# First attention: the next query tile's first two score steps issued inside the last two steps of a tile

**Trace summary.** One profiled execution on the slowest core, in us unless ns is written; L12 is line 12 of the kernel. 1 busy time (PEld: TensorE's weight loads), 2 busy tenths in 40 slices (PEclk: granted clock), 3 DMA queues, 4 the chain that ended last, 5 costly groups with the idle time before them and its releaser, 6 DMA issues. The chain is left out here.

```text
span 5400.4 us, 59465 instructions
## 1 busy us (share of the span) xinstructions
PE 4339.2 (80%) x19007; PEld 3127.6 (58%) x19029; DVE 2544.0 (47%) x3999; ACT 1790.8 (33%) x3689; POOL 930.2 (17%) x984
## 2 busy tenths in 40 slices
PE   6997896999989599765569999344497399999588
PEld 5885453666657488530046666244386377777466
DVE  4555996666653311239945454355433322222255
ACT  2221003888872222331034445122221011122255
POOL 0002100000001000000022121166400333333110
PEclk9998997999999799875567777677697599999799
DMA  3113302111014311242031110222243199999532
GB/s 114 64 64 92 93 11 51 26 25 23 23 66 157 132 56 66 80 115 67 12 68 24 36 22 6 59 69 81 90 165 110 53 379 367 365 367 365 204 125 94
DMA packets 246456, 592.17 MB, mean 110 GB/s; under 512 B 65363, under 2 KB 127001, under 8 KB 217421
## 3 DMA queue, kind: packets, MB, share of 16 engines
q1 hardware_dynamic: 194809, 313.01, 18.3%
q0 software_dynamic: 51552, 278.03, 14.6%
HBM read 464.01 MB, written 132.19 MB: 110 GB/s over the span
## 5 line engine op out<-in xcount | busy, mean ns | idle before, releaser
L1012 DVE TENSOR_TENSOR C_el<-C_e,C_eh 128x512 fp32r<-128x512 f32 (+1 forms) x544 | 373.3, 691 | 252.1 <-ACT C_eh L1044 249.9
L1043 ACT ACTIVATE C_e<-C_psS 128x512 f32<-128x512 f32 (+1 forms) x544 | 326.8, 601 | 148.8 <-PE C_psS L1064 117.5
L1044 ACT ACTIVATE C_eh<-C_psS 128x512 fp32r<-128x512 f32 (+1 forms) x544 | 323.4, 595 | 0.0
L656 DVE TENSOR_REDUCE B_mx<-B_ps 128x1 f32<-128x1024 f32 x256 | 296.8, 1217 | 22.4 <-PE B_ps L746 21.4
L2979 DVE COPY X_xT<-X_psT 128x512 f32<-128x512 f32 x64 | 44.3, 692 | 487.9 <-PE X_psT L2877 487.9
L337 PE MATMUL A_psG<-A_wh,A_uh 128*128 128x512 f32 (+1 forms) x656 | 252.0, 384 | 23.0 <-DVE A_late L447 7.8
L846 PE MATMUL M_ps<-M_kb,M_qb 96*128 96x512 bf16 (+2 forms) x320 | 147.3, 555 | 149.2 <-DVE M_mx L872 78.8
L1063 PE MATMUL C_psS<-C_qs,C_kh 128*128 128x512 f32 (+1 forms) x544 | 220.0, 404 | 47.8 <-DVE C_qs L991 40.9
L338 PE MATMUL A_psG<-A_wl,A_uh 128*128 128x512 f32 (+1 forms) x656 | 248.5, 379 | 0.0
L339 PE MATMUL A_psG<-A_wh,A_ul 128*128 128x512 f32 (+1 forms) x656 | 248.2, 378 | 0.0
L2888 PE MATMUL X_psG<-X_wg,X_xT 128*128 128x256 f32 x1024 | 233.7, 382 | 5.1 <-DMA X_wu<-in_w_up_e,X_ix 4.9
(11 more groups left out here) (507 smaller groups left out, 10140.4 us busy)
## 6 DMA issues: line engine op xcount, KB each, us to landing
y<-X_y SPq DMA_DIRECT2D x64, 512.0 KB, 4.3
L_xs<-xm SPq DMA_DIRECT2D x64, 256.0 KB
A_late<-in_w_in SPq DMA_DIRECT2D x8, 1152.0 KB, 5.1
A_x<-in_x SPq DMA_DIRECT2D x16, 512.0 KB, 4.6
gates<-A_late SPq DMA_DIRECT2D x16, 512.0 KB, 2.7
C_qq<-hT POOLq DMA_DIRECT2D x32, 256.0 KB
O_mixed<-attn SPq DMA_DIRECT2D x32, 256.0 KB, 3.8
O_gt<-gates SPq DMA_DIRECT2D x16, 512.0 KB, 4.6
```

What stands on the lines that cost most here:

```text
L656: nc.vector.reduce_max(mx[:, u // 2, u % 2:u % 2 + 1], ps[u % 2][:], AX_X).then_inc(m_done, 1)
L1012: nc.vector.tensor_tensor(el[0:rows, slot], e[0:rows, slot], eh[0:rows, slot], ALU.subtract).then_inc(el_done, 1)
L1043: nc.scalar.activation(e[0:rows, slot], psS[slot][0:rows], ACT.Exp)
L1044: nc.scalar.activation(eh[0:rows, slot], psS[slot][0:rows], ACT.Exp).then_inc(e_done, 1)
```

**Old kernel.**

| what | value |
|---|---|
| median of 3 runs (lowest to highest) | 5403.57 us (5400.78 to 5412.85) |
| profiled execution, time / span | 5401.97 us / 5400.4 us |
| mean granted TensorE clock over the span | 0.851 |
| busy TensorE / VectorE / ScalarE over the span | 80% / 47% / 33% |
| this stage's score matmuls (L1063), first and last start | 896.3 us, 1591.8 us |
| the same matmul's median busy time | 394 ns |

**Reference program.**

```python
def gqa_block(q_blk, k, v):
    s = jnp.einsum('bkgqd,bksd->bkgqs', q_blk, k).astype(jnp.float32) * (HEAD_DIM ** -0.5)
    p = jax.nn.softmax(s, axis=-1)
    return jnp.einsum('bkgqs,bksd->bkgqd', p.astype(v.dtype), v)
...
    q = apply_rope(rmsnorm(q, q_g), cos, sin)
    k = apply_rope(rmsnorm(k, k_g), cos, sin)
...
    out_real = lax.map(lambda qb: gqa_block(qb, k, v), q_real)
```

**Modification.** TensorE issues the scores of steps 0 and 1 of tile n + 1 in steps 32 and 33 of tile n, where it issued none; the first tile's two are issued ahead of the loop, and the last tile makes none. The wait for the last value product and the count `q_free` at the end of a tile are gone. GpSimd's query loads for tile n wait instead on `pv_done`, the count of value products, at the number reached when tile n - 2 has ended; the first two loads wait on nothing.

```diff
--- before.py
+++ after.py
@@ -916,7 +916,6 @@
         set_done = st.sem("set_done")
         kv_loaded = st.sem("kv_loaded")
         q_loaded = [st.sem(f"q_loaded{k}") for k in range(2)]
-        q_free = st.sem("q_free")
         s_done = st.sem("s_done")
         e_done = st.sem("e_done")
         pv_done = st.sem("pv_done")
@@ -958,15 +957,20 @@
 
             @block.gpsimd
             def _(pool):
-                with pool.Fori(0, NT // 2) as i:
+                def load_q(n, k):
+                    at = n * P
+                    q = d["hT"][0:NQ * HD, bass.ds(at, P)].rearrange("(h c) s -> c h s", c=HD)
+                    for half in range(2):
+                        pool.dma_start(qq[half * HD:(half + 1) * HD, k], q).then_inc(q_loaded[k], 16)
+                    pool.dma_start(qa[0:HD, k], q).then_inc(q_loaded[k], 16)
+                    pool.dma_start(qa[HD:HD + 1, k], d["negm1"][:, bass.ds(at, P)].unsqueeze(0)).then_inc(q_loaded[k], 16)
+
+                for k in range(2):
+                    load_q(k, k)
+                with pool.Fori(1, NT // 2) as i:
                     for k in range(2):
-                        at = (2 * i + k) * P
-                        pool.wait_ge(q_free, 2 * i + k + 1)
-                        q = d["hT"][0:NQ * HD, bass.ds(at, P)].rearrange("(h c) s -> c h s", c=HD)
-                        for half in range(2):
-                            pool.dma_start(qq[half * HD:(half + 1) * HD, k], q).then_inc(q_loaded[k], 16)
-                        pool.dma_start(qa[0:HD, k], q).then_inc(q_loaded[k], 16)
-                        pool.dma_start(qa[HD:HD + 1, k], d["negm1"][:, bass.ds(at, P)].unsqueeze(0)).then_inc(q_loaded[k], 16)
+                        pool.wait_ge(pv_done, (2 * i + k - 1) * J + 4)
+                        load_q(2 * i + k, k)
 
             @block.vector
             def _(dve):
@@ -1046,7 +1050,6 @@
             @block.tensor
             def _(pe):
                 pe.sem_inc(pv_done, 4)
-                pe.sem_inc(q_free, 2)
                 pe.wait_ge(kv_loaded, 144)
                 pe.wait_ge(kv_split, 4)
 
@@ -1070,15 +1073,15 @@
                         t = nc.tensor.transpose(psR[:, h], oT[:, g, h * P:(h + 1) * P], ident[0:HD + 1, 0:HD + 1])
                     t.then_inc(t_done, 1)
 
-                def tile(n, k, first=False):
-                    scores(n, k, 0)
-                    scores(n, k, 1)
+                def tile(n, k, first=False, last=False):
                     for j in range(J):
                         g, kt = j // KT, j % KT
                         rows = P if kt < NT else META
                         slot = (k * J + j) % 4
                         if j + 2 < J:
                             scores(n, k, j + 2)
+                        elif not last:
+                            scores(n + 1, 1 - k, j + 2 - J)
                         if j == LAG and not first:
                             turn(n - 1, 1)
                         if j == KT + LAG:
@@ -1089,14 +1092,14 @@
                         pe.wait_ge(el_done, n * J + j + 1)
                         nc.tensor.matmul(psO[g][0:HD + 1], vh[0:rows, kt, g], el[0:rows, slot],
                                          start=False, stop=(kt == KT - 1)).then_inc(pv_done, 1)
-                    pe.wait_ge(pv_done, n * J + J + 4)
-                    pe.sem_inc(q_free, 1)
-
+
+                scores(0, 0, 0)
+                scores(0, 0, 1)
                 tile(0, 0, first=True)
                 with pe.Fori(0, NT // 2 - 1) as i:
                     tile(2 * i + 1, 1)
                     tile(2 * i + 2, 0)
-                tile(NT - 1, 1)
+                tile(NT - 1, 1, last=True)
                 turn(NT - 1, 1)
```

**Outcome.** Run time stayed within half a per cent, down by 0.41%.

The kernel takes 5384.55 us after the change (median of 6 runs, 5380.18 to 5390.31) against 5406.34 us before (median of 6, 5400.78 to 5412.85): a ratio of 0.9959, 95% interval 0.9947 to 0.997, that is 22 us less, between 16 and 29. With a second set of runs of the same kernel the ratio is 0.9953 (0.994 to 0.9967).

The account below looks back on a forecast made before the run. TensorE's matmul issue, one every 0.23 us, was taken to bound the first attention. A mean edge loss of 1.7 us less 0.34 gave 1.35 us, 20 us over 15 edges: 5383.5 us, range 5373 to 5396.

Parts of the forecast that it names:

- the whole cost: Query-tile edges, rival A of the experiments: the wait is all the loss, its removal alone saves about 20 us; no chance given.
- free: Query-tile edges, rival B of the experiments: the drain is hidden, removing the wait alone saves 0 to 2 us; no chance given.
- The pace and the sum: First attention's 15 edges: 1.9 or 1.5 us lost against 0.23 us a matmul, mean 1.7, less 0.34: 20 us saved.
- The first step that failed: the copy: Tile edges: VectorE's copy of the second group's output, no longer hidden, holds up the subtraction, costing about 0.34 us.
- Queries in time: Tile edges: query loads start on the same event, VectorE splits the next queries after step 25, well ahead of step 32.
- The second step that failed: the clock: First attention: pauses may keep TensorE's clock up; at 0.93 some 49 us come, about 5433 us; thought unlikely, slower 0.03.

**Why the prediction was right, and the steps that it missed.**

**The main cause.** The kernel is faster because TensorE, which sets the pace of this stage, no longer empties at the 15 edges between query tiles. From the exponential of step 31 to that of step 8 in the next tile an ordinary edge took 14.5 us inside the loop's body (the loop does two tiles a pass) and 14.9 us elsewhere, as where the loop starts over; now every edge takes 13.3 us. The stage became 25.3 us shorter (694.9 to 669.6 us from the first exponential to the last), the kernel 22 us by the runs (ratio 0.9959, 0.9947 to 0.997).

**The two parts of an edge's cost.** One part is the drain, TensorE's wait until its last value product has landed. The other is the score slots left empty in a tile's last two steps, behind which the next value product waits for its exponential. Each half of the change was run alone. With the wait for the last value product taken away alone the stage saved 12.2 us, with the scores made ahead alone 18.5 us, with both 25.3 us. The two halves alone sum to 30.7 us, 5.4 more than both together. That excess is the slow edges, told below, about 4.8 us that either half removes and that are counted twice. Without them the halves give about 7.5 and 14.2 us (15 edges summed, with 14.52 us for each of the 7 edges in the body and 14.87 us for each of the 8 others as the reference), both together 20.6 us: nearly additive. So the empty score slots cost about twice what the drain did, and the wait was neither the whole cost nor free.

**The pace and the sum.** The prediction counted what an edge loses against TensorE's pace, 1.9 us where the loop starts over and 1.5 us in its body, and took off 0.34 us for a hold-up by a copy: 20 us in all. Ordinary edges gave 14.52 - 13.34 = 1.18 us in the body (1.16 predicted) and 14.87 - 13.34 = 1.53 us elsewhere (1.56 predicted), 20.6 us over 15. Both terms had the right size; the reason given for the 0.34 us was wrong, as told next.

**The first step that failed: the copy.** The prediction said that VectorE's copy of the second group's output would no longer hide in the pause and would hold up the subtraction by 0.34 us. A hold-up of 0.32 us is there at every edge (a step of 1.48 us where a plain one takes 1.16), but the copy doesn't make it: the exponential that comes late starts 0.23 to 0.25 us ahead of the copy at all 15 edges, and the subtraction behind the copy waits for ScalarE. The late exponential waits for a score matmul, and it is TensorE that spends the time: around the value products of the step with 16 meta keys, its matmuls start 0.23 to 0.34 us apart, 1.49 us over five of them in place of 1.16, and the profile shows no wait there on another engine. The same five intervals stand in mid-tile in the kernel before, where the prediction read its 0.34 us. So the size came out right by luck, since the place it was read from has the same 16-key step. Why the matmuls come further apart there stays open.

**Queries in time.** The prediction held that the next tile's queries, split by VectorE into high and low parts, would be there by step 32. The list of waits after the change has no wait of TensorE on that split but the one of 40.6 us at the stage's start, so the new order put no new wait on the path, and the loads' move to the other count shows no cost.

**The second step that failed: the clock.** The prediction named the pauses as what might hold the clock up, and priced the risk of losing them at 49 us. The traces show the reverse. Before the change 4 of 15 edges, in each of two traces, had the granted clock fall to 0.50 (1.2 GHz) just after the edge's two pauses, with matmuls 0.43 us apart instead of 0.23, and cost 1.0 to 1.4 us more than their like. Which edges they were differed between the traces. In both traces after the change there are none in 30 edges, the granted clock from tile 1 on is 1.00 (620 us at 604 us busy), and the pace is even to 0.03 us an edge. Transfers don't explain the falls: the edge after tile 14 was slow in both traces, with a DMA share of 0.00 while the clock was at 0.50. The Trainium skill, "TensorE: Matmul & The Clock Gate", section "What's actually happening", says that the throttled state is the default and that activity releases it. The falls agree with that in direction, 8 of 30 edges with the pauses and 0 of 30 without. The same page of the Trainium skill, section "Back-to-back issue gap", gives a gap of N / 1.2 ns for the slower clock, by which an estimate for 512 columns is 427 ns. The trace has 0.42 to 0.43 us. The prediction put this term at nothing: the slow edges cost 4.8 us on top of the 20.6. The edges that the sum was read from had the full clock, and edges with a lower one weren't looked for.

**Where luck came in.** The measured 22 us lie near the predicted 20 partly by luck. The stage itself gained 25.3 us, 4.8 of them from the slow edges that the sum didn't hold, and between the first two traces 5.6 us were lost again in a later stage.

**What isn't settled.** The spans of the first two traces differ by 19.2 us, not by the 25.3 us of the stage. The second projection, three stages later and unchanged in code, took 334.2 us instead of 328.6 at a granted clock of 0.91 instead of 0.93. Over six traces of four kernels it took 326.5 to 334.7 us. The second trace of the kernel before had 328.4 us and that after 332.7 us, so it may be more than chance, and then the change costs 4 to 6 us there; the runs don't tell.

**What to carry to other kernels.**

Where one engine sets the pace and its work is issued a fixed number of steps ahead, carry that lead over the tile's edge: the slots that stay empty while the lead is rebuilt can cost more than the wait that one sees (14.2 us against 7.5 here). A wait whose only use is to free a buffer can be put on another engine, if a count that exists already says the same. When a pause goes, price what will stay (0.32 us an edge here) from a place where the same work runs without the pause, and check by start times which engine spends it: a copy that starts after the late instruction can't have held it up. And look at all edges in the trace for ones that cost more than their like before taking one as the rule.

**What the hardware showed that was not expected.**

Two pauses close together (0.7 to 1.1 us from start to start, then 0.6 us) were followed by a fall of the granted clock to 0.50 at 8 of 30 edges, though TensorE ran at 1.00 before them (1.00 in the 10 us from 1100 us on, ahead of the slow edge shown). With the wait taken away alone (0.4 to 0.5 us, then 0.6 us) and with the scores made ahead alone (one pause of 0.5 to 1.1 us) none of 15 edges fell in either kernel; where between them it begins was not tried.

Around the value products of a step with 16 keys, TensorE's matmuls of 512 columns started up to 0.34 us apart, where those of a step with 128 keys come every 0.23 us, at a granted clock of 1.00 and with no wait that the profile shows: 0.33 us more over five matmuls, in all 16 tiles. Why is not shown.
